# RWKV inverses in a two-layer mixer network: a piece of projection products set between the value products and the transposed inverses' products, and ten idle products taken out

## The diff under test

The `yield` takes the place of the ten idle products, so `Inv` has two more phases, and the list of the order runs one piece of `rest` there, for each half and each layer. The other engines' generators get a `yield` at the same place. The number of pieces of `rest` is the same: the one piece that comes in ahead is taken from those behind the "chunk" products.

```diff
-    phases = 28
+    phases = 30
...
             x.then_inc(*p.mark(E, "bv", T))
-            K.idle(p, 1, 10)
+            yield
             p.wait_ge(*D["bv", T])
             p.wait_ge(*D["TT", T, 4, 1])
...
                 yield
                 yield
+            yield
             a.wait_ge(*self.pe["nTT", T])
...
             v().tensor_copy(M.KBV[:, T * 8:T * 8 + 8, 64:128], v64(ps[0])).then_inc(*v.mark(D, "bv", T))
             yield
+            yield
             for i in range(2):
...
                 yield
                 yield
-            yield
-            yield
+            for _ in range(3):
+                yield
...
         conv()
-        beside(inv, 1, 2)
+        beside(inv, 1, 1, 1)
         conv()
...
-        beside(inv, 2, 2)
+        beside(inv, 2, 1, 2)
         conv()
-        beside(inv, 3)
+        beside(inv, 2)
         beside(scan, 4)
```

## The computation

```python
u = rms_norm(x, mix_norm[l]) @ w_in[l]
u_ssd, u_ml, u_rw = jnp.split(u, [D_SSD_IN, D_SSD_IN + D_MLSTM_IN], axis=-1)
...
def step(s, inp):                       # RWKV-7, one token
    r_t, w_t, k_t, v_t, kk_t, a_t = inp
    sa = jnp.einsum('bhvk,bhk->bhv', s, -kk_t)
    s = (s * w_t[:, :, None, :] + sa[..., None] * (kk_t * a_t)[:, :, None, :]
         + v_t[..., None] * k_t[:, :, None, :])
    return s, jnp.einsum('bhvk,bhk->bhv', s, r_t)
```

## The kernel as it stood

| | before |
|---|---|
| median of three runs | 3259.98 us |
| profiled execution, its own time | 3260.0 us |
| its span, first to last instruction | 3258.0 us |
| mean granted clock of TensorE | 0.986 |
| PE busy | 3146.4 us (97%) |
| DVE busy | 1977.8 us (61%) |
| ACT busy | 1291.9 us (40%) |
| POOL busy | 86.0 us (3%) |

### One profiled run, no edit

How to read it: one execution, slowest core, us unless ns; L and a number is a source line. 1 busy time by engine, 2 the same in 40 slices (tenths; PEclk the granted TensorE clock), 3 DMA queues, 4 the chain that set the end, 5 groups by cost and what they waited for, 6 DMA issues and landing times.

```text
span 3258.0 us, 48791 instructions
## 1 busy us (share of the span) xinstructions
PE 3146.4 (97%) x20522; PEld 2735.1 (84%) x20522; DVE 1977.8 (61%) x2437; ACT 1291.9 (40%) x1570; POOL 86.0 (3%) x126
## 2 busy tenths in 40 slices
PE   7998999999999999999999999999999999999998
PEld 7988887998988888897888877888878888878897
DVE  5777566778777557678757655843343335444554
ACT  5444345544445344554222243222242223434443
POOL 0000100000000201000000000000000000000000
PEclk9999999999999999999999999999999999999999
DMA  6552123465562121556544412532222222322552
GB/s 241 241 213 81 51 79 120 191 246 226 214 256 100 42 101 61 205 232 233 193 150 168 162 75 102 183 136 92 96 104 84 103 84 98 119 104 97 199 190 91
DMA packets 84980, 469.46 MB, mean 144 GB/s; under 512 B 7717, under 2 KB 11525, under 8 KB 44058
## 3 DMA queue, kind: packets, MB, share of 16 engines
q1 hardware_dynamic: 77952, 451.44, 37.4%
q10 hardware_dynamic: 6810, 14.91, 1.3%
HBM read 465.23 MB, written 1.10 MB: 143 GB/s over the span
## 4 chain that ended last, share of the span: by engine, by line
PE 75%; DVE 15%; ACT 6%; DMA 2%; issue 1%; POOL 0%; DVEq 0%; ACTq 0%; SPq 0%; POOLq 0%
PE ps L102 74%; DVE lo L321 5%; ACT hi L315 3%; DVE prod L465 1%; DMA raw<-in_ffn_w_gate_up 1%; DMA raw<-in_ffn_w_down 1%; PE ps L523 1%; DVE m0restMs L1991 0%; DVE m1restMs L1991 0%; DVE xt L686 0%; DVE ct L686 0%; DVE half00fin L684 0%; DVE f21rot L856 0%; ACT f21hf_h L834 0%; DVE f10rot L856 0%
## 5 line engine op out<-in xcount | busy, mean ns | idle before, releaser
L321 DVE TENSOR_TENSOR lo<-raw,hi 128x2048 fp32r<-128x2048 f32 (+1 forms) x357 | 808.1, 2264 | 596.9 <-ACT hi L315 581.6
L315 ACT ACTIVATE hi<-raw 128x2048 fp32r<-128x2048 f32 (+1 forms) x357 | 676.8, 1896 | 587.6 <-PE ps L102 460.9
L465 DVE SCALAR_TENSOR_TENSOR prod<-raw,silb 128x1024 f32<-128x1024 f32 x288 | 352.9, 1225 | 16.8 <-ACT silb L451 1.6
L102 PE MATMUL ps<-half10hs,hi 128*128 128x512 f32 x672 | 207.3, 390 | 1.0 <-DVE lo L321 1.0
L102 PE MATMUL ps<-half00hs,hi 128*128 128x512 f32 x672 | 207.2, 390 | 1.0 <-DVE lo L321 1.0
L102 PE MATMUL ps<-half02hs,hi 128*128 128x512 f32 x672 | 207.0, 389 | 1.0 <-DVE lo L321 1.0
L102 PEld LDWEIGHTS ps<-half00hs,hi 128*128 128x128 f32 x672 | 125.9, 188 | 28.3 <-DVE lo L321 2.2
L102 PEld LDWEIGHTS ps<-half02hs,hi 128*128 128x128 f32 x672 | 126.0, 188 | 27.9 <-DVE lo L321 1.9
L102 PEld LDWEIGHTS ps<-half10hs,hi 128*128 128x128 f32 x672 | 125.9, 188 | 27.9 <-DVE lo L321 1.9
L102 PE MATMUL ps<-half02hs,lo 128*128 128x512 f32 x352 | 137.3, 390 | 0.0
L102 PE MATMUL ps<-half00hs,lo 128*128 128x512 f32 x352 | 137.0, 389 | 0.0
(11 more groups left out here) (900 smaller groups left out, 7588.5 us busy)
## 6 DMA issues: line engine op xcount, KB each, us to landing
raw<-in_ffn_w_gate_up SPq DMA_DIRECT2D x88, 1024.0 KB, 8.3
raw<-in_ffn_gu SPq DMA_DIRECT2D x88, 1024.0 KB, 4.8
raw<-in_ffn_w_down SPq DMA_DIRECT2D x85, 1024.0 KB, 5.0
raw<-in_ada_w SPq DMA_DIRECT2D x72, 1024.0 KB, 6.3
raw<-in_w_in_t SPq DMA_DIRECT2D x28, 1024.0 KB, 4.9
raw<-in_ret_w_in SPq DMA_DIRECT2D x24, 1024.0 KB, 4.8
raw<-in_w_out SPq DMA_DIRECT2D x16, 1024.0 KB, 4.9
raw<-in_w_in_n SPq DMA_DIRECT2D x12, 1024.0 KB, 4.7
```

What stands on the lines that cost most here:

```text
L102: return p().matmul(o, l, r, start=start, stop=stop, skip_group_check=True)
L315: a().activation(self.high(w), self.raw[self.place(r)][:, 0:width], ACT.Copy).then_inc(*a.mark(self.wac, w))
L321: v().tensor_tensor(self.low(w), self.raw[self.place(r)][:, 0:width], self.high(w).bitcast(F32), ALU.subtract).then_inc(*v.mark(self.wdv, w))
L465: v().scalar_tensor_tensor(out=K.prod, in0=w[:, m, :], scalar=1.0, in1=K.silb[:, n, :], op0=ALU.mult, op1=ALU.mult, accum_out=K.mods[:, l, ...
```

## Measured

Run time stayed within half a per cent, up by 0.15%.

| | before | changed |
|---|---|---|
| median, 20 runs each on one chip | 3258.96 us | 3264.48 us |
| lowest and highest | 3249.54, 3267.7 | 3258.66, 3270.22 |
| ratio | 1 | 1.0015 [1.0008, 1.0022] |
| profiled execution, own time | 3260.0 us (span 3258.0) | 3270.22 us (span 3268.3) |
| its mean granted clock | 0.986 | 0.983 |

The change makes the kernel slower by 4.9 us by the ratio (0.0015 x 3259), with 2.6 to 7.2 us in the interval. The forecast was +7.9. The profiled execution is the slowest of its twenty runs, 5.7 us above their median; so I read in it where things stand, and take sizes from three executions of the changed order.

What follows compares the result with a forecast made beforehand. PE, busy 97% of the span, was taken as the bound, through its waits and clock. Direct gains of -1.55, first-half clock +2.1 and second-half clock +7.3 made +7.9 us on 3260.0: 3268 us, range 3260 to 3275.

Steps and rivals of the forecast that it cites:

- Idle products at 0 us by their length: Ten idle products in four places, 2.50 us each, lie beside DVE's chain: removing them gains 0 us directly.
- Moving the piece: First half: six 256-column products move beside DVE's chain; PE then waits 0.7 us more for `NN`, gain 0.
- Direct gain in the second half: Six fewer 24-column products ahead of the scan's first product: 1.3 us gained in layer 0, 0.25 in layer 1.
- Clock in the first half: Longer wait ahead of `KBV`'s product lowers the clock two times in three, slowing transposed inverses' products by 1.6 us: +2.1 us.
- two bounding rows: Profiled PE waits: 1.84 us ahead of `KBV`'s product, where the clock held, and 3.2 us (298.4 to 301.6), where it fell.
- Clock in the second half: Low clock from about the value products to the scan's 512-column products, +4.05 us a layer, nine of ten executions: +7.3 us.
- What comes behind: Behind the second half's chunk products the clock is low before as well, so nothing was added there: 0 us.
- The predicted signs: Profile after: 3.3 to 3.6 us idle ahead of `KBV`'s product in both halves, second-half products behind 4 us, mean clock below 0.986.
- only the waits count: Rival: only the two long waits a layer lower the clock, 1.8 us lost each: +5.65 us, 3266 us; chance 0.2.
- The clock holds: Rival: the clock stays at 1.00 in both halves, leaving only direct gains: -1.55 us, 3258.4 us; chance 0.15.
- The delay feeds on itself: Rival: a later scan's low stretches lengthen, or both inverse stretches double: +15 us, 3275 us; chance 0.1.

Runs made afterwards that it cites:

- before again: The unchanged kernel run once more for a second profile, one execution: 3256.81 us.
- before with the twelve: Twelve idle products added in each layer, ahead of the wait with which the inverses begin, against the kernel before: 3257.2 us, ratio 0.9986.
- changed again: The changed kernel measured once more, against the kernel before on another chip: 3262.59 us, ratio 1.0008.
- changed with the twelve: The changed kernel plus twelve idle products ahead of the inverses, against the kernel before: 3252.69 us, ratio 0.9979.
- two half changes: The change in second halves alone or first halves alone, idle products kept in the other, against the kernel before: ratios 0.9999 and 0.9995.

## Afterwards

### Why the prediction was right or wrong

The direction and the range (3260 to 3275) hold. The size was 3 us too large, and the parts were off in both directions, so that the sum came this near is in part luck. For each part I compare three profiled executions in which the order of before is kept (before, before again, before with the twelve) with three of the change (changed, changed again, changed with the twelve), six layers each. Stages run between the ends of DVE's instructions:

| stage, us a layer | before's order, mean (range) | changed, mean (range) | difference |
|---|---|---|---|
| copy `KBV` to copy `NN`, first half | 8.22 (8.21 to 8.22) | 10.16 (9.70 to 10.88) | +1.95 |
| to copy `KBV`, second half | 40.14 (39.60 to 41.48) | 39.83 (39.59 to 40.93) | -0.31 |
| to copy into `S` | 8.16 (8.13 to 8.28) | 10.87 (9.51 to 12.78) | +2.71 |
| to the last update of `S` | 8.85 (8.36 to 9.80) | 8.50 (8.38 to 8.55) | -0.34 |
| to the last `Yc` of the scan | 44.95 (43.39 to 47.50) | 43.78 (43.28 to 44.46) | -1.17 |
| to DVE's last instruction on `ys_l` | 100.04 (98.96 to 101.13) | 99.43 (98.93 to 100.27) | -0.62 |

The sum is +2.2 us a layer, +4.4 in both, against +4.9 measured. That this is so near is chance: by pairs of executions the rows add up to +1.7, +9.9 and +1.7 us, and the spans differ by 10.3, 4.8 and 1.3, the rest being made outside the rows, where low stretches come and go as well. In the first and third rows all six layers of the change are above all six of before's order. The others overlap, and what they say is a tendency.

- **Idle products at 0 us by their length: right.** DVE's copy ends at the same distance from its split (5.69 and 5.68 us), sixteen idle products still fit, and before with none of them was slower, not faster.
- **Moving the piece: right.** 0.9996 [0.9985, 1.0007] with the idle products kept. In the first half PE waits 0.87 us for `NN` where it waited 0.16; predicted about 0.9:

```profile
355.37 0.34 PE L102 MATMUL ps<-m0rwkvKR,m0rwkvbe 64*64 64x64 f32 x8 [0.87 <-DVE m0yT L1425]
```

- **Direct gain in the second half, -1.55 us: too large.** The row of the scan's start gives -0.34 a layer, -0.7 in all, and part of that is clock. The 1.3 us of layer 0 were read in one execution in which the clock was low there. In the other five layers of before's order that stage took 8.36 to 8.90 us, not 9.80.
- **Clock in the first half, +2.1 us: too small.** I took a fall in two of three executions at 1.6 us. It came in every one of the six places of the changed kernel (and in both first halves of the kernel without idle products), at 1.95 us: 3.9 in all. Of the two bounding rows, the wait of 3.2 us was the one to trust whole. The price of 1.6 us holds in four of the six (+1.5 to +1.65; in layer 0 the products go from 345.51 to 349.51 here, 4.0 us in place of 2.36). In the other two the clock was low for 5.6 and 5.8 us of the stage, not 3.2 to 3.4, and it is +2.6.
- **Clock in the second half, +7.3 us: too large.** The mechanism is there, low in all six layers ahead of the scan, but at 2.71 us a layer in place of 3.65 (0.9 x 4.05), 5.4 in all. I had priced the products from the transposed inverses' on as low to the end. That is layer 1 of two executions (12.78 us, +4.6 in place of 4.05, since the products with the transposed inverses lose 2.1 us and not 1.6). In the other four layers the clock comes back before, as at 400.3 above, and it is +1.4 to +2.4.
- **What comes behind, 0 us: by the means the largest error, but only a tendency.** The forecast held all later low stretches as given. By the means about 2.1 us a layer come back in the rows behind (-0.31, -1.17, -0.62), 4.2 in all. Without them the parts would add up to -0.7 + 3.9 + 5.4 = +8.6 us, further from the measured loss than the forecast. The windows of PE over layer 0's scan, of before:

```profile
410.10:427.90 17.80, 17.80 (x166) 1.00 0.32 119
428.10:431.30 3.20, 3.20 (x10) 0.50 0.00 0
431.50:434.70 3.20, 3.20 (x32) 1.00 0.00 0
434.90:438.10 3.20, 3.20 (x9) 0.50 0.03 5
438.30:457.00 18.70, 17.44 (x109) 1.00 0.32 112
```

and of the changed kernel:

```profile
413.50:457.50 44.00, 42.71 (x323) 1.00 0.28 96
```

Such stretches inside the scan stood in 5 of 12 layers of the six executions that keep ten or more full idle products, and in none of 12 layers of the six in which the change was made in some half or the idle products were out. If layers were independent, chance would give that once in some fifty cases; but I looked for it after the fact, and why an early low stretch should spare a later one is not shown. The second profile of before speaks against it: it keeps the order and has no such stretch. It fits what the two half changes did (no loss to be seen alone), but no run was made that forces it. So the two falls are shown, and what makes the whole loss smaller than they are stays open.

The predicted signs: the wait ahead of `KBV`'s product is 3.36 us in the first half, as forecast (3.3 to 3.6), but 1.78 and 1.90 in the second, since the low clock began ahead of the value products and stretched them and the piece by what the wait then lacked. The products behind take 4.46 us in layer 1, and 4.46 in layer 0 (394.96 to 399.42), in place of the forecast 4, since 1.68 was measured on the value products and these go slower by 1.89. The mean clock is 0.983, below 0.986. One reading ahead of the sum was wrong: the idle products were not the only ones with the full array from the last level of the second half to the scan, since the products of 24 columns have the form `128*128` as well.

The rivals: *only the waits count* gave +5.65 and is closest in size, and the kernel with small idle products speaks for it in three places of four. It isn't the whole account: before had low stretches behind fully busy ones, and so has the changed kernel (from 1144.3 on, behind 3.30 us with PE busy in all of them):

```profile
1140.90:1144.20 3.30, 3.30 (x54) 1.00 0.76 303
```

The Trainium skill (TensorE: Matmul & The Clock Gate, section "The HAM clock gate (the "warmup" mystery)") has the clock follow how busy PE has been. The empty stretch from 342.2 to 345.5 and the filled one with twelve idle products agree with it; the row above, with the fall behind it, does not, if busy is the profile's busy share. *The clock holds* fell: it was low in both halves of both layers, in all three executions. *The delay feeds on itself* fell: the loss is 4.9 us and not 15, and the later stages were on the mean shorter, not longer.

### What to carry to other kernels

Products that do nothing can be worth their place: ask of each wait of some 3 us on PE what runs behind it, and how much longer that takes at the low clock, before the filler goes. But price the clock over whole executions, several of them, and not stretch by stretch: low stretches elsewhere differ from one execution of a kernel to the next, and two half changes that each measured no loss made one together. And look for the waits that have no filler yet: twelve idle products ahead of the inverses gave about as much as taking out the ten cost (4.6 and 6.5 us).

### What was not expected of the hardware

- What one edit costs seems to depend on the clock's low stretches elsewhere: the loss of the change (1.0015 [1.0008, 1.0022]) was not to be seen when a different wait, 40 us ahead, was filled (0.9979 [0.9969, 0.999] with the change, 0.9986 [0.9974, 0.9997] without, on another chip).
- The low clock costs less than its factor of two in frequency: 1.68 on the value products, 1.89 on those with the transposed inverses.
- With products that use a quarter of the array and 64 columns in the wait, the stage behind was not slower in three places of four. In two of these 1.74 and 2.05 us of wait were left behind them, as much as where the clock fell (2.06 us). It is one execution, the fastest of its eleven.
- Runs of one kernel on one chip differ by 18 us (3249.54 to 3267.7 for before), more than any edit here moves; before's two profiled executions have their low stretches in different places, two in layer 0's scan and none in the other.
